# Grouped-query attention: value product in fp32 on unsplit probabilities, two key chunks at a time in the two halves of TensorE's columns

## The chip, the cores and the metric

The kernel runs on one core of a Trainium2 chip. The metric is the time of one execution on the device in microseconds (us). Engines are named as the profile names them: PE is TensorE (PEld its weight loads), DVE VectorE, ACT ScalarE, POOL GpSimd, SP SyncE, which only issues transfers here.

## What is computed

One encoder layer over two requests (1024 and 256 tokens, width 1024), all in fp32: modulation and RMSNorm, one projection, two groups of attention heads side by side, an output projection, a two-level mixture of experts, a final norm. The change lies in the second head group: 8 query heads over 2 key/value heads, dense in both directions.

```python
def mixer_axial_gqa(q, k, v):
    B, S, Hq, Dh = q.shape
    Hkv = k.shape[2]
    G = Hq // Hkv
...
    def block(qblk):
        s = jnp.einsum('bqkgd,bskd->bkgqs', qblk, k, preferred_element_type=F32) * scale
        p = jax.nn.softmax(s, axis=-1).astype(v.dtype)
        return jnp.einsum('bkgqs,bskd->bqkgd', p, v, preferred_element_type=F32).astype(q.dtype)
```

Hq is 8, Hkv is 2, G is 4, Dh is 64. The last line is the product that is changed: probabilities times values, summed over all keys.

## The kernel before, in words

The program runs as stages one behind the other: projection, `stage_dilated` (the first head group), `stage_grouped` (the second), output projection, routing, experts. Engines inside a stage run their own instruction lists and meet at semaphores; the order of each list is written out by hand.

**stage_grouped.** Tokens stand in ten tiles of 128; `TILES` mixes the two tiles of the short request (the sample tiles) in at the fourth and seventh place. A unit `u` is a tile and one key/value head: 20 units. A unit of a main tile has four steps, one for each of its four query heads (`hh` 0 to 3), each over 1024 keys; a unit of a sample tile is one step, with all four heads over 256 keys. So there are 64 main steps and 4 sample steps. In one step:

- PE, `scores(n+2)` (L1479, L1480): the query times the keys' high and low fp32r parts, four matmuls of 512 columns, into PSUM `sc`.
- DVE, `mask(n+2)` (L1372): scales the scores and finds the row maximum. ACT, `exp` (L1307): the probabilities, in fp32.
- PE, `p_transposes(n)` (L1496): eight 128x128 transposes into the two PSUM tiles `tp0` and `tp1`.
- ACT, `keep_hi` (L1323), copies each half rounded to fp32r into `p_hi`; DVE, `keep_lo` (L1382), then subtracts that from `tp` into `p_lo`. PE may write `tp` again only after that.
- PE, `values(u - 1, hh, G)` (L1511): a quarter of the value product of the unit before. Stationary are the 128 columns of `v2`, which hold the values' high part (64) and low part (64); moving are `p_hi` and `p_lo` of four heads (512 columns). A main unit has 8 chunks of 128 keys, so 16 matmuls, four in each step, all summed in one PSUM tile `ot` of 128 rows. The upper 64 rows are the product with the values' high part, the lower 64 that with the low part.
- In some steps PE also does `use("q")` (L1535: the next unit's queries transposed, at `hh` 1) or `use("fold")` (L1529: transposes `oT` back and adds its two halves of 64 rows by a matmul with `fold`, two identities on top of each other, at `hh` 2). ACT copies `ot` to `oT` (L1343) at a unit's first step; DVE takes the folded result (L1397). `gp` is the one PSUM tile behind both uses.

POOL and SP do the merge of the first group's branches, its norm, and the loads and stores: DVE reads `far` (loaded from DRAM by SP) at L1407.

**stage_dilated.** Around its last two heads it prepares the keys and values for `stage_grouped`: SP loads the values into a part of `q` (L818), ACT rounds them to fp32r (L896), POOL subtracts (L866), and both parts lie in `v2_b`.

**Column tiles elsewhere in this kernel.** `modulate` (L610) and `vector_slice` (L618) multiply in plain fp32 with 32 stationary columns, four products at a time, each writing another 32 rows of one PSUM tile. `spread_vector` (L629) and `other_vector` (L632) are plain fp32 with 128 and 1 stationary columns. A plain fp32 product is one call in the code and two MATMUL rows in the trace; an fp32r product or a transpose is one row.

Of the kernel before, what the change touches and what calls it, by code (L numbers as in the profile page):

```python
# [22 lines left out]
F32 = mybir.dt.float32  # L23
# [700 lines left out]
def stage_dilated(nc, retired, ahead, kT_b, kL_b, v2_b, parts_b, qT_b, ident_f, ident, fold, q_dram, k_dram, v_dram, count_tab, branches, y_dram):  # L724
# [9 lines left out]
    with ExitStack() as ctx:  # L734
# [21 lines left out]
                 "exped", "tp_ready", "pT_kept", "pv_ready", "o_kept")  # L756
        (id_made, id_ready, zeros_made, pads_made, zeros_stored, counts_loaded, v_loaded, kv_loaded, qb_loaded, k_hi, q_hi,
         k_lo, q_lo, b_hi, b_lo, turned, turn_kept, scores_ready, masked, exped, tp_ready, pT_kept, pv_ready, o_kept
# [26 lines left out]
        def _(sp):  # L785
# [23 lines left out]
            for h in range(NHA):  # L809
# [29 lines left out]
            sp.wait_ge(zeros_stored, 16 * (NHA - 2))  # L839

        @block.gpsimd
        def _(pool):
# [21 lines left out]
            pool.wait_ge(b_hi, 4)  # L864
            for kv in range(NKVB):
                step = pool.tensor_tensor(v2_b[:, :, kv, 1, :], q[:, :, kv * HD:(kv + 1) * HD], v2_b[:, :, kv, 0, :].bitcast(F32),  # L866
                                          ALU.subtract)
            step.then_inc(b_lo, 1)

        @block.scalar  # L870
        def _(act):
# [12 lines left out]
            def split_hi_b(kv):  # L884
                act.wait_ge(kv_loaded, 32)
# [5 lines left out]
                if kv == 0:  # L891
                    act.wait_ge(qb_loaded, 16)
                    act.copy(parts_b[:, :, 0, :].rearrange("p (t a) d -> p t a d", a=2), q[:, 0:4, P:2 * P].rearrange("p t (a d) -> p t a d", d=HD)).then_inc(b_hi, 1)
                    return
# [239 lines left out]
def stage_grouped(nc, retired, ahead, w_out, on_a_g, on_b_g, x_all, kT, kL, v2, parts0, qT0, ident_f, ident, fold, q_dram, branches, o_dram):  # L1134
# [25 lines left out]
    with ExitStack() as ctx:  # L1160
# [4 lines left out]
        p_hi, p_lo = m.sb("p_hi", [P, 2, NT0, G, P], F32R), m.sb("p_lo", [P, 2, NT0, G, P], F32R)  # L1165
# [15 lines left out]
        tp_ready, hi_kept, lo_kept = m.sems("tp_ready", 2), m.sems("hi_kept", 2), m.sems("lo_kept", 2)  # L1181
# [16 lines left out]
        def halves(dst, u, hh, half):  # L1198

            c = NT0 // 2  # L1200
            if hh is not None:
                return dst[:, u % 2, half * c:(half + 1) * c, hh, :], tp[half][:].rearrange("p (c t) -> p c t", t=P)
# [1425 lines left out]
```

## Time and profile before

| | us |
|---|---|
| median of 3 runs (range) | 1652.41 (1646.43 to 1657.32) |
| profiled execution | 1652.98 |
| its span, first to last instruction | 1651.2 |
| stage_grouped, first score to last fold | about 530 to 767 |

Over the whole span PE is busy 90%, DVE 72%, ACT 56%, POOL 18%; the mean granted clock of TensorE is 0.946 of full speed. A row of a matmul gives its start and a modelled duration, which covers the time through the array; when matmuls follow one another, the distance between their starts is what each one costs. In the timeline a row with a count (x8) stands for so many instructions merged, its duration from the first start to the last end. In tables by stretch the busy time of PE is the union of its rows.

### The profile page before, as it was taken

How to read it: one execution, taken by the hardware profiler on the slowest of the kernel's cores; microseconds unless marked ns; L12 is line 12 of the kernel's file. 1: busy time of each engine (PE TensorE's matmuls, PEld its weight loads, DVE VectorE, ACT ScalarE, POOL GpSimd, SP SyncE). 2: the span in 40 equal slices, each digit the busy share in tenths (PEclk: the TensorE clock that was granted, in tenths of full speed). 3: DMA queues.
4: the chain of work that ended last, by engine and by line, in shares of the span. 5: the costliest groups of instructions: out<-in, count | busy, mean ns of one | idle time of the engine just before them, and what ended most of it. 6: DMA issues, size and time to landing. Idle time of an engine off the chain costs nothing. (4 is left out here: it accounts for less than half of the span.)

```text
span 1651.2 us, 24952 instructions
## 1 busy us (share of the span) xinstructions
PE 1491.4 (90%) x8126; PEld 1218.2 (74%) x8126; DVE 1184.6 (72%) x1935; ACT 925.7 (56%) x1418; POOL 292.8 (18%) x337
## 2 busy tenths in 40 slices
PE   7899999969988999997999539999999999999964
PEld 2678778759987787786888427888888888888731
DVE  2875666647765888796443458889989998998848
ACT  2412112168875877785222118887887888788721
POOL 1311101122111345432000011111111111110043
PEclk9899999979998999998999759999999999999987
DMA  9644464374754312112224466999999999999675
GB/s 350 235 153 158 133 202 154 112 229 92 174 119 118 143 59 91 59 53 62 98 93 152 153 229 224 399 405 405 405 405 399 407 403 407 401 410 398 258 254 217
DMA packets 177734, 380.59 MB, mean 230 GB/s; under 512 B 34046, under 2 KB 86638, under 8 KB 177652
## 3 DMA queue, kind: packets, MB, share of 16 engines
q1 hardware_dynamic: 164932, 333.90, 56.4%
q0 software_dynamic: 7680, 27.28, 4.5%
q10 hardware_dynamic: 5040, 18.35, 2.8%
q8 instruction: 47, 0.77, 0.2%
q14 instruction: 35, 0.29, 0.1%
HBM read 320.26 MB, written 59.23 MB: 230 GB/s over the span
## 5 line engine op out<-in xcount | busy, mean ns | idle before, releaser
L2243 DVE TENSOR_TENSOR exp_w_lo<-ahead_raw,exp_w_hi 128x1024 fp32r<-128x1024 f32 x376 | 438.1, 1220 | 52.0 <-ACT exp_w_hi L2179 47.7
L2179 ACT CAST exp_w_hi<-ahead_raw 128x1024 fp32r<-128x1024 f32 x376 | 367.8, 1050 | 51.5 <-PEq L1811 29.3
L685 PE MATMUL prj_pp<-prj_w_hi,prj_hT_hi 128*128 128x512 f32 (+1 forms) x400 | 152.0, 380 | 7.8 <-DVE prj_w_lo L207 7.8
L685 PE MATMUL prj_pp<-prj_w_lo,prj_hT_hi 128*128 128x512 f32 (+1 forms) x400 | 148.6, 371 | 0.0
L685 PE MATMUL prj_pp<-prj_w_hi,prj_hT_lo 128*128 128x512 f32 (+1 forms) x400 | 148.2, 370 | 0.0
L2140 POOL COPY exp_rows<-route_tokens 128x1 int32 (+1 forms) x30 | 34.3, 1143 | 443.9 <-PE exp_txp L2305 443.9
L2321 PE MATMUL exp_pa<-exp_w_hi,exp_xT_hi 128*128 128x512 f32 x256 | 104.5, 408 | 5.0 <-DVE exp_xT_lo L2247 5.0
L1372 DVE CUSTOM_DVE_ANT_0 gqa_s<-gqa_sc,gqa_zero 128x1024 f32<-128x1024 f32 (+1 forms) x80 | 83.8, 1059 | 32.8 <-PE gqa_sc L1480 26.6
L2321 PE MATMUL exp_pb<-exp_w_hi,exp_xT_hi 128*128 128x512 f32 x256 | 102.1, 399 | 3.8 <-DVE exp_w_lo L2243 3.8
L2321 PE MATMUL exp_pa<-exp_w_hi,exp_xT_lo 128*128 128x512 f32 x256 | 102.1, 399 | 0.0
L2321 PE MATMUL exp_pb<-exp_w_lo,exp_xT_hi 128*128 128x512 f32 x256 | 101.9, 398 | 0.0
L2321 PE MATMUL exp_pb<-exp_w_hi,exp_xT_lo 128*128 128x512 f32 x256 | 101.8, 398 | 0.0
L2321 PE MATMUL exp_pa<-exp_w_lo,exp_xT_hi 128*128 128x512 f32 x256 | 101.7, 397 | 0.0
L685 PEld LDWEIGHTS prj_pp<-prj_w_hi,prj_hT_hi 128*128 128x128 f32 x400 | 76.0, 190 | 32.1 <-issue 17.5
L996 DVE CUSTOM_DVE_ANT_0 dil_s<-dil_sc,ahead_raw 128x256 f32<-128x256 f32 x144 | 55.3, 422 | 61.0 <-PE dil_sc L1079 55.3
L437 ACT COPY prj_stage<-prj_pp 128x512 f32<-128x512 f32 (+1 forms) x40 | 21.3, 533 | 137.2 <-PE prj_pp L685 130.2
L1382 DVE TENSOR_TENSOR gqa_p_lo<-gqa_tp,gqa_p_hi 128x512 fp32r<-128x512 f32 x136 | 87.5, 684 | 4.4 <-ACT gqa_p_hi L1323 3.8
L1323 ACT CAST gqa_p_hi<-gqa_tp 128x512 fp32r<-128x512 f32 x136 | 73.4, 587 | 29.1 <-PE gqa_tp L1496 28.6
L685 PEld LDWEIGHTS prj_pp<-prj_w_hi,prj_hT_lo 128*128 128x128 f32 x400 | 76.0, 190 | 13.2
L2332 PE MATMUL exp_py<-exp_w_hi,exp_hT_hi 128*128 128x512 f32 x256 | 83.1, 405 | 2.1 <-DVE exp_hT_lo L2252 2.1
L685 PEld LDWEIGHTS prj_pp<-prj_w_lo,prj_hT_hi 128*128 128x128 f32 x400 | 76.0, 190 | 11.7
L1307 ACT ACTIVATE gqa_prob<-gqa_s,gqa_neg_max 128x1024 f32<-128x1024 f32 x64 | 74.3, 1160 | 13.7 <-DVE gqa_neg_max L1372 13.7
(343 smaller groups left out, 3528.2 us busy)
## 6 DMA issues: line engine op xcount, KB each, us to landing
ahead_raw<-in_w SPq DMA_DIRECT2D x376, 512.0 KB, 5.9
prj_ring<-in_w_ada SPq DMA_DIRECT2D x32, 512.0 KB, 5.1
y<-exp_y ACTq DMA_DIRECT2D x32, 512.0 KB, 7.1
prj_ring<-in_w_adaf SPq DMA_DIRECT2D x16, 512.0 KB, 4.9
y<-ahead_raw SPq DMA_DIRECT2D x5, 1536.0 KB, 10.2
plain_w_lo<-in_w_in SPq DMA_DIRECT2D x7, 1024.0 KB, 13.5
plain_w_hi<-in_w_ada SPq DMA_DIRECT2D x6, 1024.0 KB, 15.8
prj_x<-in_x_all SPq DMA_DIRECT2D x10, 512.0 KB, 4.2
```

What stands on the lines that cost most here:

```text
L437: act.copy(stage[:, PLACE[n]], pp[PLACE_OF[t, n] % 4][:, 0:hi - lo]).then_inc(copied[n], 1)
L685: mm = pe.matmul(pp[PLACE_OF[t, n] % 4][:, 0:hi - lo], a[:, b, k, :], w[:, k, lo:hi], start=(k == 0 and w is w_hi and a is hT_hi), stop=(k ...
L996: step = dve.tensor_tensor_reduce(s[:, n % 3, x, :], sc[n % 2][:, x * WIN:(x + 1) * WIN], counts[:, table, :], -SCALE, 3e38, ALU.add, ALU. ...
L1307: act.activation(prob[:, n % 2, :], s[:, n % 2, :], ACT.Exp, bias=neg_max[:, u % 2, hh:hh + 1], scale=-1.0, accum_out=den[:, u % 4, hh:hh ...
L1323: act.copy(*halves(p_hi, u, hh, half)).then_inc(hi_kept[half], 1)
L1372: step = dve.tensor_tensor_reduce(s[:, n % 2, c], sc[n % 2][:, c], zero[:].to_broadcast([P, w]), -SCALE, 3e38, ALU.add, ALU.min, neg_max[: ...
L1382: dve.tensor_tensor(lo, src, hi.bitcast(F32), ALU.subtract).then_inc(lo_kept[half], 1)
L2140: pool.tensor_copy(rows[:, b:b + 1], tokens[:, bass.ds(e, 1)]).then_inc(rows_ready, 1)
L2179: act.copy(w_hi[:, to, :], src).then_inc(hi_done, 1)
L2243: dve.tensor_tensor(w_lo[:, to, :], raw_at(e, c)[0], w_hi[:, to, :].bitcast(F32), ALU.subtract).then_inc(lo_done, 1)
L2321: mm = pe.matmul(out[:], a[:, b, k, :], w[:, to, r * FE:(r + 1) * FE], start=(k == 0 and w is w_hi and a is xT_hi), stop=(k == KC - 1 and ...
L2332: mm = pe.matmul(py[:, half * HALF:(half + 1) * HALF], a[:, k, :], w[:, to, half * HALF:(half + 1) * HALF], start=(k == 0 and w is w_hi an ...
```

## The change

The probabilities stay whole: ACT copies the first half (`tp0`) and DVE the second (`tp1`) into one fp32 tile `pT`. The values stay whole too: they are loaded straight into `v_b`, and the rounding on ACT and the subtraction on POOL are gone. The value product is plain fp32 with 64 stationary columns. An even chunk goes to rows 0 to 63 of `ot`, an odd chunk to rows 64 to 127, and `fold` adds them as it added the high and the low part. The product runs in two portions of a unit's four pairs, at `hh` 1 and 3, where there were four portions.

```diff
@@ stage_dilated
-                    sp.wait_ge(q_lo, 6)
-                    sp.dma_start(q[:, :, 0:P], v_dram[:, VA:VA + P].rearrange("(t p) n -> p t n", p=P)).then_inc(kv_loaded, 16)
+                    sp.dma_start(v_b[:].rearrange("p t k d -> p t (k d)"), v_dram[:, VA:VA + P].rearrange("(t p) n -> p t n", p=P)
+                                 ).then_inc(vb_loaded, 16)
...
+            sp.wait_ge(vb_loaded, 16)
...
-            pool.wait_ge(b_hi, 4)
-            for kv in range(NKVB):
-                step = pool.tensor_tensor(v2_b[:, :, kv, 1, :], q[:, :, kv * HD:(kv + 1) * HD], v2_b[:, :, kv, 0, :].bitcast(F32),
-                                          ALU.subtract)
-            step.then_inc(b_lo, 1)
...
-                act.wait_ge(kv_loaded, 32)
+                act.wait_ge(kv_loaded, 16)
...
-                for i in range(NKVB):
-                    step = act.copy(v2_b[:, :, i, 0, :], q[:, :, i * HD:(i + 1) * HD])
-                step.then_inc(b_hi, 1)
@@ stage_grouped
-        p_hi, p_lo = m.sb("p_hi", [P, 2, NT0, G, P], F32R), m.sb("p_lo", [P, 2, NT0, G, P], F32R)
+        pT = m.sb("pT", [P, 2, NT0, G, P])
...
-            def keep_hi(n):
+            def keep_pT(n):
                 u, hh = STEPS[n]
-                for half in range(2):
-                    act.wait_ge(tp_ready[half], n + 1)
-                    if hh in (0, None) and u >= 2 and half == 0:
-
-                        act.wait_ge(pv_ready, u - 1)
-                    act.copy(*halves(p_hi, u, hh, half)).then_inc(hi_kept[half], 1)
+                act.wait_ge(tp_ready[0], n + 1)
+                if hh in (0, None) and u >= 2:
+
+                    act.wait_ge(pv_ready, u - 1)
+                act.copy(*halves(u, hh, 0)).then_inc(pT_kept[0], 1)
...
-            def keep_lo(n):
+            def keep_pT(n):
                 u, hh = STEPS[n]
-                for half in range(2):
-                    dve.wait_ge(hi_kept[half], n + 1)
-                    lo, src = halves(p_lo, u, hh, half)
-                    hi, _ = halves(p_hi, u, hh, half)
-                    dve.tensor_tensor(lo, src, hi.bitcast(F32), ALU.subtract).then_inc(lo_kept[half], 1)
+                dve.wait_ge(tp_ready[1], n + 1)
+                if hh in (0, None) and u >= 2:
+
+                    dve.wait_ge(pv_ready, u - 1)
+                dve.tensor_copy(*halves(u, hh, 1)).then_inc(pT_kept[1], 1)
...
-                        pe.wait_ge(lo_kept[half], n)
+                        pe.wait_ge(pT_kept[half], n)
...
-                lo, hi = part * n_ch // of, (part + 1) * n_ch // of
-                for c in range(lo, hi):
-                    for p in (p_hi, p_lo):
-                        mm = pe.matmul(ot[:], v2[:, c0 + c, kv].rearrange("p a d -> p (a d)"),
-                                       p[:, u % 2, c].rearrange("p h t -> p (h t)"),
-                                       start=(c == 0 and p is p_hi), stop=(c == n_ch - 1 and p is p_lo))
+                pairs = n_ch // 2
+                for c in range(2 * (part * pairs // of), 2 * ((part + 1) * pairs // of), 2):
+                    for odd in range(2):
+                        mm = pe.matmul(ot[odd * HD:(odd + 1) * HD, :], v[:, c0 + c + odd, kv, :], pT[:, u % 2, c + odd].rearrange("p h t -> p (h t)"),
+                                       start=(c == 0), stop=(c == n_ch - 2))
...
-                    else:
-                        values(u - 1, hh, G)
+                    elif hh % 2:
+                        values(u - 1, hh // 2, 2)
```

The order of PE's list in the middle of `stage_grouped`, of a step with `hh` 1 and the one with `hh` 2 behind it, before:

```order
L1496 MATMUL gqa_tp<-ahead_ident,gqa_prob 128x128 x8
L1535 MATMUL gqa_gp<-kv_ident,kv_parts 128x128 x4
L1511 MATMUL gqa_ot<-gqa_p_hi,kv_v 128x512
L1511 MATMUL gqa_ot<-gqa_p_lo,kv_v 128x512
L1511 MATMUL gqa_ot<-gqa_p_hi,kv_v 128x512
L1511 MATMUL gqa_ot<-gqa_p_lo,kv_v 128x512
L1479 MATMUL gqa_sc<-kv_kT,kv_qT 128x512
L1480 MATMUL gqa_sc<-kv_kL,kv_qT 128x512
L1479 MATMUL gqa_sc<-kv_kT,kv_qT 128x512
L1480 MATMUL gqa_sc<-kv_kL,kv_qT 128x512
L1496 MATMUL gqa_tp<-ahead_ident,gqa_prob 128x128 x8
L1529 MATMUL gqa_gp<-kv_fold,gqa_oT 128x64 x4
```

And the same place now (`kv_v` is the values' tile, 128 or 64 the stationary columns of a matmul):

```order
L1487 MATMUL gqa_tp<-ahead_ident,gqa_prob 128x128 x8
L1525 MATMUL gqa_gp<-kv_ident,kv_parts 128x128 x4
L1502 MATMUL gqa_ot<-gqa_pT,kv_v 64x512 x4
L1470 MATMUL gqa_sc<-kv_kT,gqa_qT 128x512
L1471 MATMUL gqa_sc<-kv_kL,gqa_qT 128x512
L1470 MATMUL gqa_sc<-kv_kT,gqa_qT 128x512
L1471 MATMUL gqa_sc<-kv_kL,gqa_qT 128x512
L1487 MATMUL gqa_tp<-ahead_ident,gqa_prob 128x128 x8
L1519 MATMUL gqa_gp<-kv_fold,gqa_oT 128x64 x4
L1470 MATMUL gqa_sc<-kv_kT,gqa_qT 128x512
L1471 MATMUL gqa_sc<-kv_kL,gqa_qT 128x512
```

The value product stands behind the queries' transposes as a portion of four fp32 products (two pairs), and the step with the fold has none: scores follow the fold at once. The same holds at `hh` 3 (with a portion) and `hh` 0 (without).

DVE's list around the step with the fold, before:

```order
L1382 TENSOR_TENSOR gqa_p_lo<-gqa_tp,gqa_p_hi 128x4x128 x2
L1421 RECIPROCAL gqa_rsum<-gqa_near 128x8
L1372 ISA gqa_s,gqa_neg_max<-gqa_sc,gqa_zero 128x1024
L1372 ISA gqa_neg_max 128x1
L1382 TENSOR_TENSOR gqa_p_lo<-gqa_tp,gqa_p_hi 128x4x128 x2
L1397 TENSOR_TENSOR gqa_o<-gqa_gp,gqa_rden 128x256
```

And now:

```order
L1373 COPY gqa_pT<-gqa_tp 128x4x128
L1412 RECIPROCAL gqa_rsum<-gqa_near 128x8
L1363 ISA gqa_s,gqa_neg_max<-gqa_sc,gqa_zero 128x1024
L1363 ISA gqa_neg_max 128x1
L1373 COPY gqa_pT<-gqa_tp 128x4x128
L1388 TENSOR_TENSOR gqa_o<-gqa_gp,gqa_rden 128x256
```

Each step has one copy where two subtractions stood ahead of the folded result (L1397, now L1388). ACT likewise has one copy for two.

## Rows read from the trace of the kernel before

**Rows 1.** Busy time by engine: 702 to 752 us, clock, DMA; sum 530 to 768
```profile
702.00:752.00 50.00, 50.00 (x308) 42.52 (x308) 44.45 (x90) 39.89 (x75) 19.32 (x18) 1.00 0.13 44
...
sum 238.00, PE 223.60 PEld 186.88 DVE 191.78 ACT 174.93 POOL 95.11; mean PE 31.94 PEld 26.70 DVE 27.40 ACT 24.99 POOL 13.59
```
**Rows 2.** Groups by line, 530 to 768 us: busy, mean | idle before
```profile
L1496 PE MATMUL gqa_tp<-ahead_ident,gqa_prob 128*128 128x128 f32 x544 | 73.6, 279 | 7.0 <-DVE gqa_p_lo L1382 6.9
...
L1323 ACT CAST gqa_p_hi<-gqa_tp 128x512 fp32r<-128x512 f32 x136 | 73.4, 587 | 29.1 <-PE gqa_tp L1496 28.6
...
L1382 DVE TENSOR_TENSOR gqa_p_lo<-gqa_tp,gqa_p_hi 128x512 fp32r<-128x512 f32 x136 | 87.5, 684 | 4.4 <-ACT gqa_p_hi L1323 3.8
```
**Rows 3.** Timeline of PE over four steps: start, duration, what
```profile
725.70 0.47 PE L1511 MATMUL gqa_ot<-gqa_p_hi,kv_v 128*128 128x512 f32 x1
...
726.71 0.39 PE L1479 MATMUL gqa_sc<-kv_kT,gqa_qT 128*128 128x512 f32 x1
...
727.63 1.03 PE L1496 MATMUL gqa_tp<-ahead_ident,gqa_prob 128*128 128x128 f32 x8
728.42 0.53 PE L1535 MATMUL gqa_gp<-kv_ident,gqa_parts 128*128 128x128 f32 x4
728.80 0.46 PE L1511 MATMUL gqa_ot<-gqa_p_hi,kv_v 128*128 128x512 f32 x1
...
729.88 0.50 PE L1479 MATMUL gqa_sc<-kv_kT,kv_qT 128*128 128x512 f32 x1
730.22 0.39 PE L1480 MATMUL gqa_sc<-kv_kL,kv_qT 128*128 128x512 f32 x1
...
739.05 0.39 PE L1479 MATMUL gqa_sc<-kv_kT,kv_qT 128*128 128x512 f32 x1
```
**Rows 4.** Timeline of PE near 18 and 23 us: plain fp32 products
```profile
18.16 0.60 PE L618 MATMUL prj_pp<-plain_w_hi,prj_cT 128*32 128x512 f32 x4
...
18.16 1.03 PE L618 MATMUL prj_pp<-plain_w_hi,prj_cT 128*32 128x512 f32 x8
...
22.84 1.02 PE L632 MATMUL prj_pp<-prj_stage,prj_t 128*1 128x512 f32 x2
```
**Rows 5.** Timeline of PE: 32-column tiles between full-width work
```profile
154.28 1.05 PE L597 MATMUL prj_tp<-prj_ident,prj_h 128*128 128x128 f32 x8
155.26 1.07 PE L610 MATMUL prj_pm<-prj_ring,prj_cT 128*32 128x256 f32 x16
156.26 0.50 PE L685 MATMUL prj_pp<-prj_w_hi,prj_hT_hi 128*128 128x512 f32 x1
156.59 0.39 PE L685 MATMUL prj_pp<-prj_w_lo,prj_hT_hi 128*128 128x512 f32 x1
156.82 0.40 PE L685 MATMUL prj_pp<-prj_w_hi,prj_hT_lo 128*128 128x512 f32 x1
```
**Rows 6.** Timeline near 20 us: weight loads (PEld), and the matmuls then running
```profile
19.93 0.16 PEld L618 LDWEIGHTS prj_pp<-plain_w_hi,prj_cT 128*32 128x32 f32 x8 [1.65 <-DMA plain_w_hi<-in_w_ada]
...
19.93 0.64 PE L618 MATMUL prj_pp<-plain_w_hi,prj_cT 128*32 128x512 f32 x4 [0.74 <-DMA plain_w_hi<-in_w_ada]
```
**Rows 7.** Timeline of PE in the first unit: waits in brackets
```profile
537.68 1.16 PE L1496 MATMUL gqa_tp<-ahead_ident,gqa_prob 128*128 128x128 f32 x8 [0.66 <-DVE gqa_p_lo L1382]
...
540.01 0.61 PE L1479 MATMUL gqa_sc<-kv_kT,gqa_qT 128*128 128x512 f32 x1 [0.87 <-ACT gqa_qT L1329]
```
**Rows 8.** Waits around the first sample tile, 596 to 640 us: total, times, longest
```profile
DVE gqa_low L1407 <- DMA gqa_far<-far: 2.7, 1, 2.7
...
PE gqa_gp L1535 <- DVE gqa_o L1397: 1.4, 1, 1.4
```
**Rows 9.** Copies by tile or line: min/median/max in ns, first and last start
```profile
L1005 DVE COPY dil_pT<-dil_tp x72: 684/686/692, 360.6 to 521.5; 128x512 f32<-128x512 f32 x72
...
L896 ACT CAST kv_v<-ahead_raw x2: 722/723/724, 505.2 to 505.9; 128x640 fp32r<-128x640 f32 x2
```
**Rows 10.** Timeline of ACT: one exponential
```profile
729.70 1.17 ACT L1307 ACTIVATE gqa_prob<-gqa_s,gqa_neg_max 128x1024 f32<-128x1024 f32 x1
```

More of the change, by code:

```diff
@@ L721, in load_o, with stage_dilated @@
             sp.dma_start(self.raw[:, KC + t, :], o_dram[t * P:(t + 1) * P, :]).then_inc(self.o_loaded[t], 16)
-def stage_dilated(nc, retired, ahead, kT_b, kL_b, v2_b, parts_b, qT_b, ident_f, ident, fold, q_dram, k_dram, v_dram, count_tab, branches, y_dram):
+def stage_dilated(nc, retired, ahead, kT_b, kL_b, v_b, parts_b, qT_b, ident_f, ident, fold, q_dram, k_dram, v_dram, count_tab, branches, y_dram):
     near_dram, far_dram = branches
@@ L755, in stage_dilated @@
                  "qb_loaded", "k_hi", "q_hi", "k_lo", "q_lo", "b_hi", "b_lo", "turned", "turn_kept", "scores_ready", "masked",
-                 "exped", "tp_ready", "pT_kept", "pv_ready", "o_kept")
+                 "exped", "tp_ready", "pT_kept", "pv_ready", "o_kept", "vb_loaded")
         (id_made, id_ready, zeros_made, pads_made, zeros_stored, counts_loaded, v_loaded, kv_loaded, qb_loaded, k_hi, q_hi,
-         k_lo, q_lo, b_hi, b_lo, turned, turn_kept, scores_ready, masked, exped, tp_ready, pT_kept, pv_ready, o_kept
+         k_lo, q_lo, b_hi, b_lo, turned, turn_kept, scores_ready, masked, exped, tp_ready, pT_kept, pv_ready, o_kept, vb_loaded
          ) = (m.sem(n) for n in names)
@@ L1131, in _, with stage_grouped @@
             values(LAST - 1)
-def stage_grouped(nc, retired, ahead, w_out, on_a_g, on_b_g, x_all, kT, kL, v2, parts0, qT0, ident_f, ident, fold, q_dram, branches, o_dram):
+def stage_grouped(nc, retired, ahead, w_out, on_a_g, on_b_g, x_all, kT, kL, v, parts0, qT0, ident_f, ident, fold, q_dram, branches, o_dram):
     near_dram, far_dram = branches
@@ L1196, in shared_at, with halves @@
             return [(kind, u) for at, kind, u in SHARED if at == n]
-        def halves(dst, u, hh, half):
+        def halves(u, hh, half):
             c = NT0 // 2
             if hh is not None:
-                return dst[:, u % 2, half * c:(half + 1) * c, hh, :], tp[half][:].rearrange("p (c t) -> p c t", t=P)
-            return (dst[:, u % 2, 0:2, 2 * half:2 * half + 2, :], tp[half][:].rearrange("p (h c t) -> p c h t", h=2, t=P))
+                return pT[:, u % 2, half * c:(half + 1) * c, hh, :], tp[half][:].rearrange("p (c t) -> p c t", t=P)
+            return (pT[:, u % 2, 0:2, 2 * half:2 * half + 2, :], tp[half][:].rearrange("p (h c t) -> p c h t", h=2, t=P))
         @block.sync
@@ L2542, in hybrid_encoder_kernel @@
         m = Memory(nc, ctx, "kv", retired)
[L2543 removed]
+        kT, kL, v_b = m.sb("kT", [P, NKVB, T], F32R), m.sb("kL", [P, NKVB, T], F32R), m.sb("v", [P, NT, NKVB, HD])
         partsB, qTB = m.sb("parts", [P, NHB, 2, HD], F32R), m.sb("qT", [P, NHB // NKVB, P], F32R)
         ident_f, ident, fold = ahead.ident, m.sb("ident", [P, P], F32R), m.sb("fold", [P, HD])
[L2546 to L2547 removed]
+        stage_dilated(nc, retired, ahead, kT, kL, v_b, partsB, qTB, ident_f, ident, fold, q, k, v, count_tab, branches, y)
+        stage_grouped(nc, retired, ahead, w_out, on_a_g, on_b_g, x_all, kT, kL, v_b, partsB, qTB, ident_f, ident, fold, q, branches, o)
     with ExitStack() as ctx:
```

12 lines of the change are left out of this document (4 added, 8 removed).

## The prediction

> **What bounds the kernel now.** I read the table by stretch first. In the middle of the grouped stage (702 to 752 us) PE is busy 50.00 of 50.00 us at full clock, DVE 44.45, ACT 39.89 and the DMA engines 13% [rows 1]. Over 530 to 768 us PE's rows cover 223.6 of 238 us, so at most 14.4 us can come from waits that vanish. The groups by line show the same from the other side: ACT sat idle 28.6 us ahead of its copies for PE's transposes, PE only 6.9 us for DVE's subtraction [rows 2]. PE bounds the stage. A busy PE may still be a PE that only drains, so I then read the starts in the timeline: a step begins where the last ended, with no wait, and four steps take 739.05 - 726.71 = 12.34 us [rows 3]. What the change does to that period is what counts; 13 units go through it in full.
>
> **The value product on PE, before.** A portion of four matmuls takes from its first start to the next score 726.71 - 725.70 = 1.01 us; the one behind the queries' transposes takes 729.88 - 728.80 = 1.08 and makes the score behind it slower, 0.34 us to the next start [rows 3] where 0.23 is usual (156.82 - 156.59 in [rows 5]), so 0.11 more. The two others of the four are like the first. Sum for a unit: 3 x 1.01 + 1.08 + 0.11 = 4.22 us.
>
> **The same, after.** Whether two products in two halves of the columns run together decides everything here. The trace has plain fp32 column tiles of 32. Four matmuls of 512 columns end 0.60 us after their start, eight end after 1.03: a second round of four costs 0.43 us [rows 4]. Two passes of a product alone (L632) end after 1.02 us, with the same 0.43 between them. So one plain fp32 product is two passes of 0.43, and the tiles beside it are free. Two chunks then cost 0.86 us, where four fp32r rows cost 4 x 0.23 = 0.92: nearly nothing is gained in the rounds themselves.
>
> Going in and out of column tiles has a price, from [rows 5]. Eight transposes take 155.26 - 154.28 = 0.98 us to the first tile row, against 728.42 - 727.63 = 0.79 without [rows 3]: 0.19. The sixteen rows there are four rounds of 256 columns, 4 x 0.215 = 0.86 of the 1.00 us until full-width work starts: 0.14. The first full-width row then takes 0.33 instead of 0.23: 0.10. A portion of four products is therefore 0.19 + 4 x 0.43 + 0.14 + 0.10 = 2.15 us, two for a unit 4.30. The two steps that lose their portion put scores right behind transposes or the fold, and that first row costs about 0.10 more each (as the 0.33 above): 4.50. Against 4.22 that is 0.28 us more for a unit, 13 x 0.28 = 3.6 us. The three eight-chunk calls (two in sample steps, one at the end), 16 x 0.23 = 3.7 before, become 0.43 + 8 x 0.43 = 3.9; the products of the four sample units, of four rows each, gain and lose 0.3. Together **+4.4 us on PE**. The bounds: with no price for the switches, 35 calls x 0.43 = 15 us less, -10.6; with 64 columns switching at twice the price of 32, +19. I take the measured price, since it is the same kernel's and the same kind of switch.
>
> The Trainium skill ("TensorEngine Tiling (Array Packing)", Key Properties) says of the same place that "Changing tiling mode (not just tile) drains the TensorE". By that a switch would cost a drain and a refill, which the 0.43 us in and out agree with, while its table of Theoretical Speedup would give 2x for 64 columns, or 68 pairs x 0.86 = 58 us, the rounds without the switches; by that alone PE's part would be -10.6 instead of +4.4.
>
> **ACT and DVE.** ACT loses 68 of 136 copies of 0.587 us, about 40 us; DVE loses 136 subtractions of 0.684 us and gets 68 copies of 0.686 (L1005 in [rows 9]), about 46 us. In the middle of the stage both lie beside a full PE and are worth nothing. They count where PE waits:
> - In the first unit PE waits 0.66 us for the subtraction and 0.87 us for ACT's query copy, which stands behind the two roundings [rows 7]: -1.3 us.
> - At a sample tile PE waits 1.4 us for DVE to take the folded result, behind two subtractions [rows 8]; one copy of 0.69 is gone: -0.7, twice: -1.4 us. The 2.7 us there for `far` are a load's, and stay.
> - At the stage's end the last transposes are kept by both engines at once instead of one after the other; PE has the fold and a portion to do meanwhile: 0.
>
> **The rest.** ACT's two roundings of the values (2 x 0.723 us at 505 us [rows 9]) and POOL's two subtractions go. PE has no wait there that ends on them: 0, at best -1.4. SP issues the values' load without the wait for `q_lo`; the load has the same bytes, and its first reader is 40 us away: 0. DVE now waits for `pv_ready` itself, but that product ended a step earlier: 0.
>
> **A wait that grows, and its slack.** The portion at `hh` 3 now ends 1.1 us later against its step, and ACT is queued behind it: the copy of `ot` (0.59), then an exponential (1.17 and about 0.1 for the sum, [rows 10]), then its half of the transposes (0.59). From the end of the portion, 0.2 for the way through the array: 0.2 + 0.59 + 1.27 + 0.59 = 2.65 us. PE needs that half after scores (4 x 0.23 + 0.10), transposes (0.87) and scores (0.92): 2.81 us. It holds by 0.16 us, which is the thinnest place of the new order. In my sum: 0.
>
> **Sum.** +4.4 - 1.3 - 1.4 = +1.7 us on the profiled execution's 1652.98, which lies 0.6 above the median of the runs shown: 1652.41 + 1.7 is 1654.1, and with the -1.4 at best of the rounding half counted **1653 us**, no change.
>
> **Rivals.**
> 1. *The two halves run one after another.* Slower. Then 136 products x 2 passes x 0.43 = 117 us stand where 58.5 do, +58.5, and the stage goes from 237 to about 295 us: **1711 us**. It decides if a pass in one half holds the other back; anything beyond a third of a pass (20 us) crosses 1%. Against it are the four-fold rounds of [rows 4]; for it only that no tile of 64 columns stands in this trace. 6%.
> 2. *Weight loads are exposed.* Each pass waits for its own weights, for what the eight loads of L618 take together, 0.16 us, or for half of it: 136 rounds x 0.08 to 0.16 = 11 to 22 us, **1664 to 1675**. Against it: those eight loads are over in 0.16 us from 19.93, while the first four matmuls run to 20.57 [rows 6], so the second pass's weights are loaded under the first. 3%. The Trainium skill ("TensorE: Matmul & The Clock Gate", Part 3) has the rule behind this one: weight loads overlap running matmuls "only when row_grp differs", and here both halves use all rows. The trace disagrees, for tiles of 32.
> 3. *The thin place fails, or the switch costs more for 64 columns.* 0.3 us for each of 15 units, or some 0.2 more for each of 35 calls: +5 to +8, **1659 to 1662**. 8%.
> 4. *Relief counts for more, or switches cost less.* If most of PE's 14.4 us without rows went, or the switch were half price (-7.5): **1640 to 1646**. For it: DVE at 89% busy leaves small waits that a merged row hides. Against it: the largest waits are a load's and the start of the stage. 10%.
> 5. *The change doesn't do what it says.* The order of PE's list shows it does, 64 columns and two portions. 0.
>
> **Chances and range.** The forecast 73% (its own range 1648 to 1658), rivals 6, 3, 8 and 10%. A measurement of this kernel can tell about 1% from no change, 16.5 us. Beyond that to the fast side lies only the cheap end of rival 4: 3%. To the slow side lie rivals 1 and 2: 9%. Within 1%: 88%. The range takes in rivals 3 and 4 and the foot of 2: 1641 to 1667 us.
>
> **What would show it.** Of the value product's rows: pairs with starts a few ns apart, rounds 0.43 us apart (rival 1: one row every 0.43, rival 2: rounds of 0.5 or more). About 0.3 us from the last start of a portion's last round, beyond its 0.43, over the way out and the next row. A unit's period of 12.6 us against 12.34; DVE at about 34 of 50 us busy in the middle, PE still without a wait. In the first step of a unit, no wait of the transposes for ACT's copy. The forecast is wrong in kind if the stage's length moves by more than 10 us, or if time moves in another stage, since nothing else is touched.

## The result, and the profile after

Over 17 runs each, on the same chips, the change takes 1645.7 us (1641.92 to 1655.22) and the kernel before 1652.2 (1646.43 to 1657.32). The ratio is **0.9972, 95% interval [0.996, 0.9984]**: 4.6 us less, between 2.6 and 6.6. (The two medians alone lie 6.5 us apart.) The time lies in the range that I gave, and the kernel got faster by less than 1%; but I had forecast 1653, with 1648 to 1658 for the likeliest case, and the gain is real.

The profiled execution of the change took 1643.68 us, its span is 1642.0, the mean granted clock 0.951. Busy time by stretch of the grouped stage, after. Columns: stretch, its length, busy us (instructions) of PE, PE's weight loads, DVE, ACT, POOL, then granted clock, DMA share, GB/s. The stretches are the first unit, 18 steps (four and a half units), the first sample region (11 steps, two of them sample steps), 18 steps of which the last 11 are the second sample region, three units, and the tail.

```profile
528.46:541.71 13.25, 12.46 (x65) 9.80 (x65) 9.88 (x19) 8.98 (x17) 4.15 (x7) 0.89 0.87 307
541.71:596.82 55.11, 55.11 (x337) 37.94 (x336) 37.14 (x78) 37.03 (x67) 23.11 (x22) 1.00 0.24 86
596.82:636.72 39.90, 36.63 (x234) 26.41 (x233) 25.98 (x68) 25.09 (x54) 15.79 (x15) 1.00 0.19 61
636.72:699.14 62.42, 58.94 (x369) 41.44 (x368) 40.52 (x100) 39.45 (x81) 28.17 (x27) 1.00 0.24 77
699.14:736.66 37.52, 37.52 (x229) 25.89 (x228) 26.07 (x57) 24.33 (x45) 16.09 (x16) 1.00 0.17 58
736.66:763.25 26.59, 18.90 (x114) 11.04 (x112) 10.32 (x23) 8.10 (x15) 9.84 (x9) 0.94 0.08 30
```

The same stretches of the kernel before, cut at the same transposes:

```profile
530.24:546.84 16.60, 14.75 (x64) 11.05 (x65) 12.17 (x23) 11.02 (x21) 4.38 (x7) 0.80 0.91 338
546.84:601.43 54.59, 54.59 (x337) 46.30 (x337) 48.41 (x96) 45.08 (x85) 22.42 (x22) 1.00 0.17 58
601.43:644.78 43.35, 38.95 (x238) 32.68 (x237) 33.14 (x79) 30.49 (x66) 16.39 (x16) 0.96 0.18 56
644.78:709.87 65.09, 60.29 (x370) 50.51 (x369) 51.56 (x119) 48.19 (x98) 28.25 (x27) 0.97 0.23 74
709.87:746.87 37.00, 37.00 (x229) 31.47 (x228) 33.07 (x69) 29.66 (x56) 16.58 (x16) 1.00 0.17 59
746.87:772.80 25.93, 18.03 (x110) 14.88 (x108) 13.44 (x28) 10.48 (x19) 9.16 (x9) 0.93 0.08 31
```

The plain units are a little longer (55.11 for 54.59, 37.52 for 37.00), the tail too. The time comes from three places: the first unit (-3.35), and the sample steps (43.35 to 39.90, and 65.09 to 62.42, which holds the second region: 42.99 to 40.07 of it). The stage is 234.79 us for 242.56, so **-7.8**. Outside it only the preparation of the values is changed, yet the stretches of the 13 profiles of this study differ by up to 4 us from one execution to the next (the output projection with the routing 201.1 to 205.2, the experts 611.1 to 615.3). That is why I compare stages below, beside the ratios. A stage is read from one execution of each kernel, and how much it varies between executions was not measured.

The groups by line after, 528 to 764 us, as in [rows 2] (busy, mean ns | idle before):

```profile
L1487 PE MATMUL gqa_tp<-ahead_ident,gqa_prob 128*128 128x128 f32 x544 | 70.9, 273 | 2.1 <-DVE gqa_pT L1373 2.1
L1502 PE MATMUL gqa_ot<-gqa_pT,kv_v 128*64 128x512 f32 x272 | 65.7, 605 | 0.0
...
L1373 DVE COPY gqa_pT<-gqa_tp 128x512 f32<-128x512 f32 x68 | 46.6, 686 | 1.8 <-PE gqa_tp L1487 1.8
L1314 ACT COPY gqa_pT<-gqa_tp 128x512 f32<-128x512 f32 x68 | 39.1, 575 | 29.1 <-PE gqa_tp L1487 29.1
```

PE's transposes wait 2.1 us for DVE where they waited 6.9, and DVE's 87.5 us of subtractions are 46.6 us of copies. PE after, as in [rows 3] (start, duration, what):

```profile
701.97 0.50 PE L1470 MATMUL gqa_sc<-kv_kT,kv_qT 128*128 128x512 f32 x1
...
704.79 1.03 PE L1487 MATMUL gqa_tp<-ahead_ident,gqa_prob 128*128 128x128 f32 x8
705.58 0.54 PE L1525 MATMUL gqa_gp<-kv_ident,kv_parts 128*128 128x128 f32 x4
706.05 1.94 PE L1502 MATMUL gqa_ot<-gqa_pT,kv_v 128*64 128x512 f32 x8
707.92 0.50 PE L1470 MATMUL gqa_sc<-kv_kT,gqa_qT 128*128 128x512 f32 x1
708.26 0.39 PE L1471 MATMUL gqa_sc<-kv_kL,gqa_qT 128*128 128x512 f32 x1
...
714.48 0.50 PE L1470 MATMUL gqa_sc<-kv_kT,gqa_qT 128*128 128x512 f32 x1
```

A portion has eight rows (four products, two passes each) and takes 707.92 - 706.05 = 1.87 us: four rounds of 0.43 and 0.15 more, on the way in and out. The score behind it takes 0.34. Four steps take 714.48 - 701.97 = 12.51 us against 12.34; I had 12.62.

**The theories.** A: what PE gained is the queues of ACT and DVE, which now hold one pass for two, at the few places where PE waited for them; PE's own list got longer, as forecast. B: PE's list got shorter somewhere that I mis-costed, and the queues count for the small sum that I gave them. The first four experiments part the change in these two halves, the next ask which queue, which wait, and what the clock adds (TensorE's granted clock has two levels in these rows, 1.2 and 2.4 GHz).

### The profile page after: what moved, and what is told of

It is laid out like the page before. It is cut to its first block and busy times, and to the rows that moved or that the text cites. A ratio compares the mean times of both kernels' runs of the same rounds, so it can differ in the third digit from the quotient of the medians.

```text
span 1642.0 us, 24829 instructions
## 1 busy us (share of the span) xinstructions
PE 1486.6 (91%) x8126; PEld 1183.6 (72%) x8126; DVE 1142.7 (70%) x1867; ACT 892.3 (54%) x1348; POOL 291.0 (18%) x335
## 5 line engine op out<-in xcount | busy, mean ns | idle before, releaser
L685 PEld LDWEIGHTS prj_pp<-prj_w_hi,prj_hT_lo 128*128 128x128 f32 x400 | 76.0, 190 | 13.2
L2322 PE MATMUL exp_py<-exp_w_lo,exp_hT_hi 128*128 128x512 f32 x256 | 80.6, 396 | 0.0
L2322 PE MATMUL exp_py<-exp_w_hi,exp_hT_lo 128*128 128x512 f32 x256 | 80.6, 396 | 0.0
```

The costliest lines, as they stand in the source:

```text
L685: mm = pe.matmul(pp[PLACE_OF[t, n] % 4][:, 0:hi - lo], a[:, b, k, :], w[:, k, lo:hi], start=(k == 0 and w is w_hi and a is hT_hi), stop=(k ...
L2322: mm = pe.matmul(py[:, half * HALF:(half + 1) * HALF], a[:, k, :], w[:, to, half * HALF:(half + 1) * HALF], start=(k == 0 and w is w_hi an ...
```

## The experiments

Each ratio is to the kernel before, on the same chip, and "stage" is the stretch of the profiled execution from the first grouped score to the output projection: 242.6 us before, 234.8 after.

**1. The new list of PE, with the old load on ACT and DVE.** ACT copies both halves, and DVE reads both again into a tile that nobody uses; PE waits for it.

```diff
-                act.copy(*halves(u, hh, 0)).then_inc(pT_kept[0], 1)
+                for half in range(2):
+                    act.wait_ge(tp_ready[half], n + 1)
+                    act.copy(*halves(u, hh, half)).then_inc(copied[half], 1)
...
-                dve.tensor_copy(*halves(u, hh, 1)).then_inc(pT_kept[1], 1)
+                for half in range(2):
+                    dve.wait_ge(copied[half], n + 1)
+                    whole, src = halves(u, hh, half)
+                    dve.tensor_tensor(halves(u, hh, half, rest)[0], src, whole, ALU.subtract).then_inc(pT_kept[half], 1)
```

> The changed kernel, with ACT and DVE loaded as before: ACT copies both halves of the transposes, DVE then subtracts each copy from its half into a tile that nobody reads, and PE waits for DVE. PE's list is that of the change. Theory A (the gain comes from ACT and DVE alone, at the places where PE waited for them, the clock it lost there included; PE's own list is some 0.17 us a unit longer): the gain goes and 2 to 4 us are lost, 1654 to 1657 us, ratio to before 1.001 to 1.003; four steps in the middle stay at 12.51 us. Theory B (the column tiles bring the gain): stays at 1645 to 1648. Theory C (the gain comes from the values' rounding and subtraction that fell away in the stage ahead): stays at 1645 to 1648 too, told from B by the next kernel.

Measured: 1657.82 us, ratio 1.0058 [1.0038, 1.0078], stage 251.6. The new list alone costs +9.0 us of stage, so B falls, and the relief is worth 16.8. That is more than I expected (1.001 to 1.003): four steps in the middle take 39.08 / 3 = 13.03 us, not 12.51. Experiment 10 shows why.

**2. The old list of PE, with the new load.** One rounding on ACT, one on DVE, nothing subtracted; PE multiplies the high part twice. The low part of the probabilities is left out of the result.

```diff
-                    act.copy(*halves(p_hi, u, hh, half)).then_inc(hi_kept[half], 1)
+                act.copy(*halves(p_hi, u, hh, 0)).then_inc(lo_kept[0], 1)
...
-                    dve.tensor_tensor(lo, src, hi.bitcast(F32), ALU.subtract).then_inc(lo_kept[half], 1)
+                dve.tensor_copy(*halves(p_hi, u, hh, 1)).then_inc(lo_kept[1], 1)
...
-                    for p in (p_hi, p_lo):
+                    for again in range(2):
```

> The kernel before, with ACT copying only the first half of the transposes and DVE only the second, both into the high part; the low part of the probabilities is left out of the computation and the high part is multiplied twice, so that PE's list is that of before. Values are still rounded and split. Theory A: it gains what the change gained and the 2 to 3 us that PE's new list costs: 1641 to 1644 us, ratio 0.993 to 0.996. Theory B: stays at 1651 to 1653. Theory C: stays at 1651 to 1653, since the values' split is still there.

Measured: 1632.05 us, ratio 0.99 [0.9877, 0.9922], stage 227.2. Here is the other side of the square: relief with the old list -15.3, and the new list on top of it +7.6 (234.8 - 227.2). Theory A had given 0.993 to 0.996; the relief is larger than that. The values are still split in this kernel, and the stretch that splits them is no longer for it (182.9 us, 183.7 in the change): that part is worth nothing.

**3. The halves of the columns one after the other.** The first half of a unit's chunks goes into columns 0 to 63, the second into 64 to 127, so neighbours share a half.

```diff
-                pairs = n_ch // 2
-                for c in range(2 * (part * pairs // of), 2 * ((part + 1) * pairs // of), 2):
-                    for odd in range(2):
+                per = n_ch // 2
+                for c in range(part * n_ch // of, (part + 1) * n_ch // of):
+                    side, at = divmod(c, per)
```

> The changed kernel with its chunks shared out otherwise: the first half of a unit's chunks goes to rows 0 to 63, the second to rows 64 to 127, so that products next to each other use the same half of the columns (in sample units, of two chunks, they still lie side by side). If passes in the two halves run together in the change and one half works its passes off one by one, a portion takes 8 x 0.43 = 3.44 us in place of 1.72: 33 portions x 1.72 = +57 us, 1702 us. If halves never ran together, no change.

Measured: 1697.21 us, ratio 1.0288 [1.0258, 1.0318], stage 287.9. PE in this kernel:

```profile
600.89 3.65 PE L1502 MATMUL gqa_ot<-gqa_pT,kv_v 128*64 128x512 f32 x8
604.47 0.50 PE L1470 MATMUL gqa_sc<-kv_kT,gqa_qT 128*128 128x512 f32 x1
```

The same eight rows take 3.58 us where they took 1.87: 1.71 more, four rounds of 0.43. So in the change the two halves do run together, whole rounds of them.

**4. Four portions, as before.** A portion of one pair behind every step.

```diff
-                    elif hh % 2:
-                        values(u - 1, hh // 2, 2)
+                    else:
+                        values(u - 1, hh, G)
```

> The changed kernel with the value product in four portions of one pair, one in each step, as before. Each unit goes into the column tiles and out twice more. By the prices of the trace of before, 0.43 us a switch less 0.10 for the two first rows that were slow anyway: 2 x 0.33 x 13 units = 9 us more, 1654 us. If two portions were worth something for another reason (ACT's or DVE's waits), it would be off that by some us.

Measured: 1650.34 us, ratio 1.0007 [0.9992, 1.0021], stage 241.8. A unit takes 39.48 / 3 = 13.16 us, 0.65 more than in the change: two more switches at 0.33 us each. The stage grew by 7.0 us, where 9 were expected.

**5. One portion.** The whole product behind the second step of a unit.

```diff
-                    elif hh % 2:
-                        values(u - 1, hh // 2, 2)
+                    elif hh == 1:
+                        values(u - 1, 0, 1)
```

> The changed kernel with the whole value product of a unit in one portion, at its step with hh 1. Two more portions cost 0.65 us a unit (four portions against two: 13.16 against 12.51 us for four steps), so one fewer is worth 0.33: 13 x 0.33 = 4.3 us, 1641 us, ratio 0.9945, if ACT and DVE keep up over the 3.4 us in which PE does nothing for them. If they fall behind in the three steps of 1.8 us that then follow each other, the gain is lost: 1646 us or more.

Measured: 1644.7 us, ratio 0.9972 [0.9953, 0.9991], the same as the change. The saved switch does not arrive: a unit takes 37.79 / 3 = 12.60 us, not 12.2. PE now has three steps in a row without a product, and waits there for DVE's half of the transposes (0.8 us in those three units, of the 1.3 that are missing). The stage is 240.2 us, 5.4 more than in the change, and the sample regions are 42.65 and 42.89 us long for 39.90 and 40.07. The first of them:

```profile
598.16:640.81 42.65, 39.30 (x235) 28.94 (x234) 26.09 (x68) 25.05 (x54) 15.78 (x15) 0.92 0.19 57
```

Its granted clock is 0.92, where the change has 1.00: behind two waits of 0.78 and 0.68 us the rows from 603.1 to 609.9 ran at 1.2 GHz. The same two waits stand in the change's trace without such rows behind them. This execution took 1650.74 us, 6 over the median, so I can't say how often that happens.

**6. The kernel before, with the gap weights a step later.** DVE's small steps that wait for the load of `far` stand behind the third step of a unit, not the second, and ACT's exponential of them behind the fourth, not the third.

```diff
-                if u % 2 == 0 and hh == 2:
+                if u % 2 == 0 and hh == 3:
                     weigh(u // 2)
...
-                if u % 2 == 0 and hh == 1:
+                if u % 2 == 0 and hh == 2:
                     gaps(u // 2)
```

> The kernel before, with DVE reading far one step later (gaps at hh 2, ACT's weights at hh 3), so that the load has landed. In the trace of before DVE stands 2.7 us for it at either sample tile, PE then waits 2.3 and 2.0 us for DVE, and its granted clock is half for 3.5 us behind each wait, 1.7 us lost. Theory A (waits and the clock they cost are where the change gained): 2.3 + 2.0 + 2 x 1.7 = 7.7 us less, 1644 us, ratio 0.9955. If the clock has no part in it: 4.3 us less, 0.9975. If the wait only moves: no change.

Measured: 1646.1 us, ratio 0.9967 [0.995, 0.9983], stage 235.4. The sample regions take 39.57 and 41.04 us for 43.35 and 42.99. So the wait that I had called "a load's" was worth some 5 us (2.8 to 8.3 by the ratio), and an order of DVE's list removes it. The ratio holds both of my forecasts, 0.9955 with the clock's part and 0.9975 without, so it does not part them.

**7. The change, with the same edit** (the same lines).

> The changed kernel with the same move. Its PE still waits 0.94 + 0.88 and 1.1 + 0.9 us for DVE behind the load, at full clock. Theory A: 3.8 us less, 1642 us, ratio to before 0.995, and less than what the move gives to the kernel before, since the change has taken part of it already. If both gain the same, what the change gained lay elsewhere.

Measured: 1643.27 us, ratio 0.9948 [0.993, 0.9965], stage 235.0. In the change the same edit leaves the stage where it was (234.8): the sample regions are 1.0 us shorter together (40.29 and 38.72 for 39.90 and 40.07), the first unit is 0.9 longer. By the ratios alone the edit gives 0.0033 to the kernel before and 0.0024 to the change, which can't be told apart; only the regions say that the change had taken most of it already. The ratio is the lowest of all that compute in full precision, but 0.0024 below that of the change is no more than the untouched stages vary by, and whether the edit gains anything here stays open.

**8. The kernel before, with its two longest waits filled.** At the steps where PE waits for DVE in the two sample regions, the scores are computed three times, which adds 1.8 us of PE work to each.

```diff
-                    scores(n + 2)
+                    scores(n + 2, 3 if n in (FIRST_OF[8] + 3, FIRST_OF[14] + 3) else 1)
```

> The kernel before, with PE kept at work in its two long waits: in the two steps ahead of them the scores are multiplied three times over, the last result standing, 8 more rows of 0.23 us in a wait of 2.3 and 2.0 us. If the clock fell because PE stood still, it now stays at full, the 3.5 us at half clock behind each wait are gone and the kernel gets faster by 2 x 1.7 = 3.4 us though PE does more work: ratio 0.998, and the stretch around each sample tile shorter by 1.7 us. If the clock has another cause: no change or up to 1 us slower.

Measured: 1647.45 us, ratio 0.9977 [0.9962, 0.9993], regions 42.08 and 41.69 us. With more work, PE is done 1.3 us sooner, in each. The first region of the kernel before shows why (timeline of PE; the wait stands in brackets):

```profile
631.17 1.16 PE L1496 MATMUL gqa_tp<-ahead_ident,gqa_prob 128*128 128x128 f32 x8 [2.30 <-DVE gqa_p_lo L1382]
...
632.80 0.63 PE L1479 MATMUL gqa_sc<-kv_kT,gqa_qT 128*128 128x512 f32 x1
633.23 0.63 PE L1480 MATMUL gqa_sc<-kv_kL,gqa_qT 128*128 128x512 f32 x1
...
634.51 1.68 PE L1496 MATMUL gqa_tp<-ahead_ident,gqa_prob 128*128 128x128 f32 x8
635.95 0.47 PE L1511 MATMUL gqa_ot<-gqa_p_hi,kv_v 128*128 128x512 f32 x1
```

Behind the wait of 2.30 us the scores stand 0.43 apart, where they stand 0.23 apart at full clock, and eight transposes take 1.44 for 0.87: TensorE ran at its lower level (1.2 GHz) for about 3.5 us. That costs 4 x 0.2 + 0.57 = 1.4 us on top of the wait. Behind the second wait, of 1.95 us, the scores stand 0.43 apart too. The granted clock of the region was 0.96 there and 1.00 with the filled wait:

```profile
599.07:641.15 42.08, 39.48 (x246) 32.79 (x245) 32.92 (x79) 30.29 (x66) 16.40 (x16) 1.00 0.19 58
```

**9. The change, with ACT copying both halves.** **10. With DVE copying both.** These say which of the two queues counts. The diff is that of 9; 10 has the loop on DVE and the `pass` on ACT.

```diff
-                act.copy(*halves(u, hh, 0)).then_inc(pT_kept[0], 1)
+                for half in range(2):
+                    act.wait_ge(tp_ready[half], n + 1)
+                    act.copy(*halves(u, hh, half)).then_inc(pT_kept[half], 1)
...
-                dve.tensor_copy(*halves(u, hh, 1)).then_inc(pT_kept[1], 1)
+                pass
```

> The changed kernel, but ACT copies both halves of the turned probabilities and DVE none, so ACT's queue is as full as before the change and DVE's is emptier than after it. PE's list is that of the change. Stage (first grouped score to the store after the tail) was 242.6 us before, 234.8 after, 251.6 with ACT and DVE both reading both halves. Theory A (each engine's own queue holds PE where PE waits for it): the two sample regions, whose waits in the kernel before were for DVE (2.3 and 1.4 us), keep their gain (39 to 41 us each), while the first unit, where PE waits for the query copy behind ACT's copies, goes back from 13.3 towards 15 to 16.6 us; the plain units get 0.1 to 0.4 us longer each (query copy at unit start, thin place of 0.16 us now short by 0.57 on one step of four). Stage 238 to 243 us, ratio 0.999 to 1.002. Rival B (only the length of the chain from PE over ACT to DVE and back counted, 1.3 us before against 0.7 after): two copies on one engine are again 1.2 us in a row for the second half, so both this kernel and its twin with DVE alone lose about the same, 5 to 8 us. Rival C (DVE's queue alone was the trouble): this kernel is no slower than the change, stage 233 to 236 us, ratio 0.996 to 0.998.

> The changed kernel, but DVE copies both halves of the turned probabilities and ACT none, so DVE's queue is as full as before the change (two passes of 0.69 us a step) and ACT's is emptier than after it. PE's list is that of the change. Theory A (each engine's own queue holds PE where PE waits for it): the first unit keeps most of its gain (13.3 to 14.5 us against 16.6 before), while the sample regions, where PE waits for what DVE does behind those passes, go back from 39.9 and 40.1 us towards 41.5 to 43.5; the plain units get 0 to 0.3 us longer each. Stage 238 to 243 us, ratio 0.999 to 1.002. Rival B (the length of the chain alone): the same loss as its twin with ACT alone, 5 to 8 us. Rival C (DVE's queue alone was the trouble): this kernel gives nearly all of the relief back, stage 245 to 251 us, ratio 1.002 to 1.006, and its twin gives none back.

Measured: ACT alone 1642.33 us, ratio 0.9959 [0.9939, 0.9979], stage 234.6; DVE alone 1662.3 us, ratio 1.0079 [1.0058, 1.0101], stage 253.4. That is rival C, and more of it than I gave (245 to 251): with the new list of PE, DVE's queue alone is the trouble, and the 253.4 are the 251.6 of experiment 1 again. Theory A held for the first unit only, which went from 13.25 to 14.24 us with ACT full (and to 15.26 with DVE full). With the old list of PE the two queues were only relieved together (experiment 2), so how its 15.3 us divide between them is not shown. PE's waits in the stage with DVE alone (us in total, times, longest):

```profile
PE gqa_tp L1483 <- DVE gqa_pT L1369: 8.4, 21, 2.4
...
PE gqa_gp L1521 <- DVE gqa_o L1384: 2.8, 2, 1.4
```

With ACT alone:

```profile
PE gqa_sc L1466 <- ACT gqa_qT L1320: 4.6, 3, 1.6
...
PE gqa_gp L1521 <- DVE gqa_o L1384: 1.0, 2, 0.5
```

Of DVE's copy nothing is left there. With DVE alone, a step that has no product on PE shows the chain. PE first:

```profile
568.75 1.04 PE L1483 MATMUL gqa_tp<-ahead_ident,gqa_prob 128*128 128x128 f32 x8
...
570.32 0.39 PE L1467 MATMUL gqa_sc<-kv_kL,gqa_qT 128*128 128x512 f32 x1
570.93 1.16 PE L1483 MATMUL gqa_tp<-ahead_ident,gqa_prob 128*128 128x128 f32 x8 [0.22 <-DVE gqa_pT L1369]
```

And DVE at the same time:

```profile
568.95 1.23 DVE L1359 CUSTOM_DVE_ANT_0 gqa_s<-gqa_sc,gqa_zero 128x1024 f32<-128x1024 f32 x1 [1.36 <-PE gqa_sc L1467]
570.10 0.08 DVE L1359 DVE_READ_ACCUMULATOR2_ANT gqa_neg_max<- 128x1 f32 x1
570.10 1.28 DVE L1369 COPY gqa_pT<-gqa_tp 128x512 f32<-128x512 f32 x2
571.30 1.22 DVE L1359 CUSTOM_DVE_ANT_0 gqa_s<-gqa_sc,gqa_zero 128x1024 f32<-128x1024 f32 x1
```

DVE's mask starts when PE's scores end (568.95); only then come its copies, the first until 570.70, the second until 571.30. PE wants the first half's tile free at 570.32 + 0.23 = 570.55 and the second's four transposes later, at about 570.95. Both are late. In the change DVE has only the second half, and would be done at 570.70: by this estimate it fits by 0.25 us. In the kernel before, every step had its portion of 1.0 us on PE besides, and two passes fitted. ACT has as long a row of work, but its exponential waits for a mask of a step earlier, and so starts early.

**11. ACT copies both, and the gap weights come later.** The edits of 7 and 9 together.

> The changed kernel with two small edits at once: ACT copies both halves of the turned probabilities (alone: ratio 0.9959 to the kernel before, stage 234.6 us), and DVE takes the gap weights one step later, ACT with them (alone: 0.9948). If DVE's queue is what holds PE in the sample steps, the first edit already empties it there, and the second adds little: stage 233 to 235 us, ratio 0.994 to 0.996. If the two add up (0.9959 x 0.9948 / 0.9972), 0.9935 or below. If ACT's queue, now with the weights' exponentials right behind the copies, gets in PE's way, 0.997 or above. None of these is far from the others: only a ratio outside 0.993 to 0.997 would tell more than that the edits don't disturb each other.

Measured: 1645.85 us, ratio 0.998 [0.9964, 0.9997], where I had put ACT's queue in PE's way. The stage speaks against that: it is 234.6 us, as with ACT alone, and PE's waits for ACT are the same. The projection (204.9 us) and the experts (614.2) were long in the profiled execution. Two kernels with the same stage, 0.9959 and 0.998: differences of 0.2% between such ratios are not the stage's. None of 7, 9 and 11 can be told from the change by its stage: 235.0, 234.6 and 234.6 us for 234.8.

## Why the prediction was wrong

**The two terms, measured.** The square of experiments 1 and 2:

| stage, us | old load on ACT and DVE | new load |
|---|---|---|
| old list of PE | 242.6 | 227.2 |
| new list of PE | 251.6 | 234.8 |

- *PE's list: forecast +4.4, measured +7.6 with the new load, +9.0 with the old.* Right in sign and in mechanism: rounds of 0.43 that hold two chunks (experiment 3), in 33 calls (I had counted 35), 0.33 us for a switch (experiment 4; I had 0.19 + 0.14, and 0.10 for the next row), a portion of 1.87 us. The term was mis-sized on the side of before. I took 12.34 us for four steps as PE's own cost; with the load off ACT and DVE the same list takes 36.44 / 3 = 12.15. The 0.19 are waits. In [rows 3] a score's weights waited for ACT's copy of the queries under a running portion, and I booked the 0.11 behind it as the price of the place. The waits of PE's weight loads over 710 to 747 us, before, of which experiment 2 has none in the same three units:

```profile
PEld gqa_sc L1479 <- ACT gqa_qT L1329: 0.7, 2, 0.4
PEld gqa_sc L1479 <- ACT kv_qT L1329: 0.4, 1, 0.4
```

  So the list costs 12.51 - 12.15 = 0.36 us for a unit, 4.7 for 13. The other 2.9 lie in the sample steps and the tail, and I have not parted them further. With the old load part of the +9.0 is the chain of experiment 10, 0.52 us for a unit.
- *Relief: forecast -2.7, measured -15.3.* **This is the step that failed**, and with it the sum: -7.8 in the stage for +1.7. Between before and experiment 2 the first unit gives 3.2, the two sample regions 4.4 and 4.1, the plain units and the rest 3.6. In the prediction's part on ACT and DVE I had counted four waits of PE, two in the first unit and one for the folded result at each of two sample tiles, and nothing behind them. PE's waits are the smaller part: summed over the stretches its time without rows goes from 19.0 us to 13.2, its busy time from 223.6 to 214.0. Of those 9.6 us some 4.4 are the clock, by an estimate from the stretches' lengths and granted clocks (rows at 1.2 GHz cost 8.8 us before and 4.4 in experiment 2, where only the first unit and the tail are below 1.00, at 0.88 and 0.89). Some 3 are weight loads that waited under a running row, if every unit has the 0.19 of the three above. The other 2 stay open.
- *The first unit: forecast -1.3, measured -3.35.* Before, it had waits of 0.66 and 0.87 us [rows 7] and behind them rows at half clock, with a granted clock of 0.80; after, one wait of 0.68 and a clock of 0.89. The first rows of the stage run at 1.2 GHz in both kernels.
- *"The 2.7 us for `far` are a load's, and stay."* They stayed on DVE and went from PE. DVE's wait over 590 to 720 us, before:

```profile
DVE gqa_low L1407 <- DMA gqa_far<-far: 7.9, 3, 2.8
```

After:

```profile
DVE gqa_low L1398 <- DMA gqa_far<-far: 8.2, 3, 2.8
```

And what PE felt of it in the first sample region, with the other waits there of 0.5 us and more, before (I had counted the `gqa_o` alone):

```profile
PE gqa_tp L1496 <- DVE gqa_p_lo L1382: 2.7, 2, 2.3
PE gqa_gp L1535 <- DVE gqa_o L1397: 1.4, 1, 1.4
```

After:

```profile
PE gqa_tp L1487 <- DVE gqa_pT L1373: 0.9, 1, 0.9
PE gqa_sc L1470 <- DVE gqa_neg_max L1363: 0.9, 1, 0.9
PE gqa_gp L1525 <- DVE gqa_o L1388: 0.8, 1, 0.8
PE gqa_sc L1475 <- ACT gqa_qT L1320: 0.7, 1, 0.7
```

When `far` lands, PE still has to wait for what DVE has queued ahead of the half that PE needs. Before, the first half needs mask and one subtraction, the second half another one (PE goes on at 631.17, as shown in experiment 8):

```profile
628.81 0.17 DVE L1407 TENSOR_TENSOR gqa_low<-gqa_near,gqa_far 128x8 f32<-128x8 f32 x1 [2.73 <-DMA gqa_far<-far]
...
630.34 1.28 DVE L1382 TENSOR_TENSOR gqa_p_lo<-gqa_tp,gqa_p_hi 128x512 fp32r<-128x512 f32 x2
```

  After, the first half is ACT's and need not wait for DVE, the second needs mask and one copy:

```profile
623.18 0.17 DVE L1398 TENSOR_TENSOR gqa_low<-gqa_near,gqa_far 128x8 f32<-128x8 f32 x1 [2.59 <-DMA gqa_far<-far]
...
623.91 0.60 PE L1487 MATMUL gqa_tp<-ahead_ident,gqa_prob 128*128 128x128 f32 x4
625.45 0.66 PE L1487 MATMUL gqa_tp<-ahead_ident,gqa_prob 128*128 128x128 f32 x4 [0.94 <-DVE gqa_pT L1373]
```

  From DVE's first step on `far` to PE's next transposes it is 2.36 us before and 2.27 after, nearly the same; but after, four transposes (0.44 us) are done by then. That accounts for 0.5 of the 1.36 us by which the wait shrank. The other 0.8 is that the load landed earlier against PE's own list: PE's scores ended 0.06 us behind DVE's first step on `far` before, and 0.89 after. No run isolates why. PE's time without rows in this region fell by only 1.1 us (4.40 to 3.27), since waits for the mask and for ACT's copy of the queries have come up in place of it (0.9 and 0.7). The clock gave more: 0.96 before and 1.00 after is 1.7 us of 43.35. I read who ended DVE's wait, and not how long the way from there to PE was. Experiment 6 shows the wait's worth (5 us of ratio, -3.8 and -2.0 in the regions), experiment 7 that in the change some 1 us of it is left.
- *"At most 14.4 us can come from waits that vanish."* No bound for what relief can give: 15.3 came, though only 5.8 of it out of PE's time without rows. The busy rows of PE hold rows at half clock, and waits of weight loads under rows whose ends are modelled. The 1.4 us behind one wait (experiment 8) were in none of my terms.
- *Rivals.* Rival 4 came true in its time, 1640 to 1646, and in "relief counts for more", and I gave it 10%. Its condition did not: most of PE's time without rows stayed (19.0 us to 15.2 in the change), and a switch cost what I had taken. I had put against it that the largest waits are a load's. Rival 1 is excluded by experiment 3. Rival 2 too: the weights' loads take 0.13 to 0.14 us under the running pass, and the rounds stay at 0.43.

```profile
L1502 PEld LDWEIGHTS gqa_ot<-gqa_pT,kv_v x8: 132/137/137, 706.1 to 707.0; 128*64 128x64 f32 x8
L1502 PE MATMUL gqa_ot<-gqa_pT,kv_v x8: 593/593/644, 706.1 to 707.4; 128*64 128x512 f32 x8
```

  (Duration in ns: min, median, max.) By the Trainium skill ("TensorE: Matmul & The Clock Gate", Part 3) such loads overlap "only when row_grp differs"; the trace disagrees, for 64 columns as it did for 32. (The Mechanism in the same Part also lets a load for "the background weight buffer" go ahead of running matmuls, and these rows are in line with that.) The other page that I weighed in the Trainium skill, "TensorEngine Tiling (Array Packing)", gives up to 2x for 64 columns in Theoretical Speedup, and the rounds show it: four of 0.43 where one half after the other takes eight (experiment 3).
- *The thin place on ACT*, 0.16 us of slack, held: PE has no wait in the plain units. The place that counts was DVE's, 0.25 us wide by the estimate in experiment 10, and I had not looked there, since DVE's load fell. Experiments 1 and 10 fell into it: 13.03 us for a unit.
- *The values' rounding, 0:* right (experiment 2).

Not settled: the stage is 7.8 us shorter in the two profiles, the ratio says 4.6 us, at most 6.6. The untouched stretches vary by as much, but I can't name the one that took it back.

## What to carry to other kernels

A wait whose releaser is late for its own reason is still shortened by what stands between the two: count the passes that the engine in the middle has ahead of the one that is waited for, and take them, or the wait itself, out of the way in its queue (experiment 6) before touching the load. Where an engine looks full, look for rows at half clock and for weight loads that wait, before its idle time is taken as the most that can be won. And when work is bundled into fewer, larger portions, check the steps that are left without one: the chains of the other engines have to fit into the shortest step, not the mean.

## What the runs showed that I had not expected

- More work made the kernel faster: 2 x 1.8 us of repeated scores in PE's two longest waits gave back 1.3 us in each region (experiment 8), since the granted clock stayed at 1.00. A wait of 2.30 us was followed by some 3.5 us at 1.2 GHz; in the change, waits of 0.7 to 0.9 us had no such rows behind them in this region. That is no rule for short waits: in experiment 5 two of them, 0.78 and 0.68 us, were followed by almost 7 us at 1.2 GHz.
- 64-column products in plain fp32 run in the two halves at once, at 0.43 us a round of 512 columns and 0.33 us for going in and out.
- The same 136 copies cost nothing on ACT alone (stage 234.6 us, a copy 0.59) and 18.6 us on DVE alone (253.4, a copy 0.68), with DVE busy for 39.0 of 47 us and ACT for 37.1 of 47 in the plain units. The engines were about equally full; by the rows of experiment 10, what the queue waits for first made the difference.
